# Two sequences of a hybrid decoder layer, alternated in one list of sixteen steps

## The edit

The sixteen pairs go through one list of steps in which the sequences alternate in the middle: (0,0) to (0,4), (1,0), (0,5), (1,1), (0,6), (1,2), (0,7), (1,3) to (1,7), written as (sequence, q). Every step has the regular form of the list, the two steps behind the last pair too. Two scan states and two halos of the convolution are held, one per sequence; keys, index keys and values get twelve slots of a pair each in place of eight. The room for it comes from laying the tiles `WT`, `X_sb`, `Xd_sb`, `yoff_sb` and `t2_sb` over `tmp`, and `rL` over `uT`, with waits for their last readers and writers.

```diff
@@ -140,12 +140,40 @@
 
 def build(nseq=2, nt=16):
     L = nt * 128
-    assert nt % 4 == 0
+    assert nt == 16
     topk = min(256, L // 4)
     assert topk == 256
     ntok = nseq * L
+    assert nseq == 2
     NPS = nt // 2
     NP = nseq * NPS
+    KS = 12
+
+    ahead = 5
+    steps = [(0, q) for q in range(ahead)]
+    for q in range(NPS - ahead):
+        steps += [(1, q), (0, ahead + q)]
+    steps += [(1, q) for q in range(NPS - ahead, NPS)]
+    assert sorted(steps) == [(s, q) for s in range(2) for q in range(NPS)]
+    last_a = steps.index((0, NPS - 1))
+
+    def seq(p):
+        return steps[p][0]
+
+    def qi(p):
+        return steps[p][1]
+
+    def slot(p, q):
+
+        return (NPS * seq(p) + q) % KS
+
+    def row(u):
+
+        return (seq(u // 2) * nt + 2 * qi(u // 2) + u % 2) * 128
+
+    def keys_free(p, done):
+
+        return done[2 * (last_a + 1)] if NPS * seq(p) + qi(p) >= KS else 0
     nc = bass.Bass("TRN2", target_bir_lowering=False)
     es = ExitStack()
 
@@ -257,17 +285,21 @@
     convb32 = take(F32, [1, 1024])
 
     cur[0] = phase_base
-    kT = take(BF16, [128, L])
-    kiT = take(BF16, [128, L])
-    v1 = take(BF16, [128, nt, 192])
+    kT = take(BF16, [128, KS * 256])
+    kiT = take(BF16, [128, KS * 256])
+    v1 = take(BF16, [128, 2 * KS, 192])
     xt = take(F32, [128, 1024])
     xb = take(BF16, [128, 2, 1024])
+    ur_base = cur[0]
     uT = take(BF16, [128, 8, 256])
+    cur[0] = ur_base
+    rL = take(F32, [128, 8, 128])
     qT = [take(BF16, [128, 4, 256]) for _ in range(2)]
     qiT = take(BF16, [128, 2, 256])
     kiraw, kicen, kirs = [take(F32, [128, 256]) for _ in range(3)]
     kisq = kiraw
     xbcT = take(BF16, [128, 8, 259])
+    halo = [take(BF16, [128, 8, 3]) for _ in range(2)]
     sz = [take(F32, [128, 2, 512]) for _ in range(2)]
     S2 = take(F32, [128, 2, L])
     negm = take(BF16, [128, 2, L])
...
@@ -286,23 +318,26 @@
     hn = xb
     hnT = take(BF16, [128, 8, 256])
     r32 = [take(F32, [128, 512]) for _ in range(2)]
+    tmp_base = cur[0]
+    WT = take(BF16, [128, 8, 128])
+    X_sb = take(BF16, [128, 8, 64])
+    Xd_sb = take(BF16, [128, 8, 64])
+    yoff_sb = take(F32, [128, 8, 64])
+    t2_sb = take(F32, [128, 8, 64])
+    tmp_end = cur[0]
+    cur[0] = tmp_base
     tmp = take(F32, [128, 2, 1024])
+    assert cur[0] == tmp_end
     BCT = take(BF16, [128, 4, 256])
     ssd_tok = [take(BF16, [128, 512]) for _ in range(2)]
     Hn_sb = take(F32, [128, 8, 64])
     y_sb = take(F32, [128, 512])
-    H_sb = take(F32, [128, 8, 64])
-    Hbf = take(BF16, [128, 8, 64])
+    H_sb = [take(F32, [128, 8, 64]) for _ in range(2)]
+    Hbf = [take(BF16, [128, 8, 64]) for _ in range(2)]
     aT = take(BF16, [128, 32, 256])
     xs_tok = take(F32, [128, 2, 512])
-    rL = take(F32, [128, 8, 128])
     GT_sb = take(F32, [128, 4, 128])
-    WT = take(BF16, [128, 8, 128])
-    X_sb = take(BF16, [128, 8, 64])
-    Xd_sb = take(BF16, [128, 8, 64])
     B_tok = take(BF16, [128, 2, 256])
-    yoff_sb = take(F32, [128, 8, 64])
-    t2_sb = take(F32, [128, 8, 64])
 
     al = es.enter_context(nc.psum_tensor("al", [128, 2048], F32))
     be = es.enter_context(nc.psum_tensor("be", [128, 2048], F32))
...
@@ -391,29 +427,23 @@
     def cut(stage, p, n):
         return [(stage, p, k) for k in range(n)] if 0 <= p < NP else []
 
-    def first(p):
-        return p < NP and p % NPS == 0
-
     def s_I(p):
-        return cut("I", p, len(units(2 * p % nt)) + len(units(2 * p % nt + 1))) if 0 <= p < NP else []
+        return cut("I", p, len(units(2 * qi(p))) + len(units(2 * qi(p) + 1))) if 0 <= p < NP else []
 
     def s_AT(p):
-        return cut("AT", p, 4 * (p % NPS) + 5) if 0 <= p < NP else []
+        return cut("AT", p, 4 * qi(p) + 5) if 0 <= p < NP else []
 
     def idx_before_at(p):
-        return p if p + 1 >= NP or first(p + 1) else p + 1
+        return min(p + 1, NP - 1)
 
     def normed_before(p):
-
-        more = p + 2 < NP and not first(p + 1) and not first(p + 2)
-        return p + 3 if more else min(p + 2, NP)
+        return min(p + 3, NP)
 
     def turned_before(p):
-
-        return max(p - 1, 0) if p % NPS <= 1 else p - 2
+        return max(p - 2, 0)
 
     def at_before_idx(p):
-        return p - 1 if first(p) else p - 2
+        return max(p - 2, -1)
 
     def s_mix(po, pa):
         o, a, t = cut("O", po, 5), cut("A", pa, 13), cut("O2", po, 2)
@@ -422,25 +452,16 @@
     def s_X(p, lo, hi):
         return cut("X", p, 20)[lo:hi]
 
-    order = []
-    for p in range(NP + 2):
-        pa = p + 1 if p + 1 < NP and not first(p + 1) else -1
-        up, dn = cut("U", p - 2, 16), cut("D", p - 2, 16)
-        if first(p) or p >= NP:
-            order += weave(s_AT(p - 1), weave(up, s_X(p - 1, 0, 10)) + weave(dn[0:8], s_X(p - 1, 10, 19))
-                           + cut("AN", p, 2) + dn[8:16])
-            order += cut("F", p - 2, 1) + s_X(p - 1, 19, 20)
-            order += s_mix(p - 1, p if p < NP else -1)
-            order += s_I(p) + cut("T", p, 1) + cut("AN", pa, 2) + cut("SN", p, 1)
-            order += weave(cut("S", p, 6), s_mix(-1, pa)[0:9]) + s_mix(-1, pa)[9:]
-        else:
-            order += weave(weave(s_I(p), up), s_X(p - 1, 0, 10)) + cut("T", p, 1)
-            both = weave(s_AT(p - 1), dn)
-            h = len(both) // 2
-            order += weave(both[0:h], s_X(p - 1, 10, 19))
-            order += weave(both[h:], cut("AN", pa, 2) + cut("SN", p, 1))
-            order += cut("F", p - 2, 1) + s_X(p - 1, 19, 20)
-            order += weave(cut("S", p, 6), s_mix(p - 1, pa)[0:9]) + s_mix(p - 1, pa)[9:]
+    order = cut("AN", 0, 2) + s_mix(-1, 0)
+    for n in range(NP + 2):
+        up, dn = cut("U", n - 2, 16), cut("D", n - 2, 16)
+        order += weave(weave(s_I(n), up), s_X(n - 1, 0, 10)) + cut("T", n, 1)
+        both = weave(s_AT(n - 1), dn)
+        h = len(both) // 2
+        order += weave(both[0:h], s_X(n - 1, 10, 19))
+        order += weave(both[h:], cut("AN", n + 1, 2) + cut("SN", n, 1))
+        order += cut("F", n - 2, 1) + s_X(n - 1, 19, 20)
+        order += weave(cut("S", n, 6), s_mix(n - 1, n + 1)[0:9]) + s_mix(n - 1, n + 1)[9:]
 
 
 
...
@@ -882,6 +906,7 @@
             if k < 2:
                 act.wait_ge(p_xT, 2 * p + k + 1)
                 act.wait_ge(p_z, 2 * p)
+                act.wait_ge(o_WT, 4 * max(p - 1, 0))
                 e.activation(out=uT[:, :, k * 128:(k + 1) * 128],
                              in_=bb(k).bitcast(BF16).rearrange("p (a b) -> p a b", a=8),
                              func=AF.Copy).then_inc(a_uT, 1)
...
@@ -910,7 +935,7 @@
             elif k <= 9:
                 bank = (3, 0, 1, 3)[k - 6]
                 act.wait_ge(p_xbc, 4 * p + k - 5)
-                act.wait_ge(o_halo, p + 1)
+                act.wait_ge(o_halo, 2 * p + 1)
                 e.activation(out=xbcT[:, 2 * (k - 6):2 * (k - 6) + 2, 3:259],
                              in_=bb(bank).rearrange("p (a b) -> p a b", a=2), func=AF.Copy).then_inc(a_xbc, 1)
                 if k == 7:
...
@@ -1027,6 +1052,7 @@
             if k in (0, 1):
                 act.wait_ge(o_negcs, p + 1)
                 act.wait_ge(o_WT, 2 * u)
+                act.wait_ge(p_z, 2 * min(p + 2, NP))
                 act.wait_ge(p_L, 2 * u + k + 1)
                 for hh in range(4):
                     h = 4 * k + hh
...
@@ -1082,6 +1109,9 @@
                 act.wait_ge(a_r1, 2 * p + 1)
                 e.activation(out=r1, in_=sd1, func=AF.Exp, scale=-0.5).then_inc(a_r1, 1)
                 act.wait_ge(a_r1, 2 * p + 2)
+                act.wait_ge(p_y, 2 * (p + 1))
+                act.wait_ge(p_H, 2 * (p + 1))
+                act.wait_ge(o_H, 2 * (p + 1))
                 for a in range(2):
                     act.wait_ge(d_out[a], 16 * p)
                     e.activation(out=tmp[:, a, :], in_=bb(2 * a, 2), func=AF.Copy,
@@ -1114,6 +1144,9 @@
 
         def stage_F(p, k):
             act.wait_ge(p_dn, 16 * (p + 1))
+            act.wait_ge(p_y, 2 * min(p + 2, NP))
+            act.wait_ge(p_H, 2 * min(p + 2, NP))
+            act.wait_ge(o_H, 2 * min(p + 2, NP))
             for a in range(2):
                 act.wait_ge(o_h1, 2 * (p + 1))
                 e.activation(out=tmp[:, a, :], in_=bb(2 * a, 2), func=AF.Square,
...
@@ -1310,22 +1343,23 @@
                 store(idx)
 
         def stage_A(p, k):
-            if k == 0 and p % NPS == 0:
-                if p == 0:
-                    e.memset(v1[:, :, 64:128], 1.0).then_inc(o_init, 1)
-                pool.wait_ge(a_Hbf, 2 * p)
-                e.memset(flat(H_sb), 0.0).then_inc(o_init, 1)
-                pool.wait_ge(p_yoff, 2 * p)
-                e.memset(flat(Hbf), 0.0).then_inc(o_init, 1)
+            if k == 0 and p == 0:
+                e.memset(v1[:, :, 64:128], 1.0).then_inc(o_init, 1)
+                for s in range(2):
+                    e.memset(flat(H_sb[s]), 0.0).then_inc(o_init, 1)
+                    e.memset(flat(Hbf[s]), 0.0).then_inc(o_init, 1)
```

(79 more changed lines are left out.)

## What the kernel has to compute

```python
for i in range(DEPTH):                                   # DEPTH = 1
    u = rms_norm(h, norm_pre_mix[i])
    proj = u @ w_in[i]
    q, k, v, qi, ki, wi, z, xbc, dt = jnp.split(proj, offsets, axis=-1)
    ...
    attn = sparse_attention(q, k, v, qi, ki, wi, rel_bias)   # score, top 256, attend
    ssd = ssd_mixer(z, xbc, dt, ...)                         # convolution of 4, chunked scan
    mix = jnp.concatenate([attn, ssd], axis=-1) @ w_out[i]
    h = h + rms_norm(mix, norm_post_mix[i])
    f = rms_norm(h, norm_pre_mlp[i]) @ w_mlp_up[i]
    f = jnp.square(jax.nn.relu(f)) @ w_mlp_down[i]
    h = h + rms_norm(f, norm_post_mlp[i])

def block(i):                                            # in sparse_attention, 128 queries
    dots = jnp.einsum("bthd,bsd->bths", qib, k_idx_f) * (IDX_DIM ** -0.5)
    score = jnp.einsum("bth,bths->bts", wb, jax.nn.relu(dots))
    score = jnp.where(causal[None], score, -jnp.inf)
    _, idx = lax.top_k(score, n_sel)                     # n_sel = 256
    ...
```

## Where the time went without the edit

| | |
|---|---|
| time of three runs | 3108.53, 3114.12, 3163.02 us (median 3114.12) |
| profiled execution: span of the slowest core | 3105.5 us (cores 3087.9 to 3105.5 us) |
| mean granted TensorE clock | 0.892 on each die |
| busy: PE, VectorE, ScalarE, GpSimd | 2240.6, 1872.5, 1559.8, 1169.1 us |
| chain that ended last | PE 43%, VectorE 23% (of it the bisection 14%), ScalarE 11%, DMA 9% |

### Its profile

How to read it: one execution, slowest core, us unless ns; L and a number is a source line. 1 busy time by engine, 2 the same in 40 slices (tenths; PEclk the granted TensorE clock), 3 DMA queues, 4 the chain that set the end, 5 groups by cost and what they waited for, 6 DMA issues and landing times.

```text
span 3105.5 us, 46367 instructions; the slowest of 8 cores (3087.9 to 3105.5 us)
## 1 busy us (share of the span) xinstructions
PE 2240.6 (72%) x14573; PEld 1374.0 (44%) x14573; DVE 1872.5 (60%) x3131; ACT 1559.8 (50%) x2719; POOL 1169.1 (38%) x931
## 2 busy tenths in 40 slices
PE   1001759797979788876687979898878787784867
PEld 0000536464545363632435645555454453632525
DVE  1000174758797989989300546577878989989100
ACT  2212555556555565554454555556555555654542
POOL 0221135352625251442322525353535261432433
PEclk9999869898989899898798989898989898897888
DMA  6997426555555353532235655555544543532345
GB/s 182 322 324 263 149 69 204 185 182 190 170 179 174 137 184 115 186 121 102 89 136 177 204 196 192 185 197 180 181 160 160 180 157 130 163 109 82 116 156 197
DMA packets 141040, 526.46 MB, mean 170 GB/s; under 512 B 15361, under 2 KB 18433, under 8 KB 138754
## 3 DMA queue, kind: packets, MB, share of 16 engines
q1 hardware_dynamic: 134210, 498.86, 48.5%
q0 software_dynamic: 6592, 24.64, 2.0%
HBM read 480.45 MB, written 42.99 MB: 169 GB/s over the span
## 4 chain that ended last, share of the span: by engine, by line
PE 43%; DVE 23%; ACT 11%; DMA 9%; issue 7%; POOL 5%; DVEq 0%; SPq 0%; ACTq 0%; POOLq 0%
DVE arena L1245 14%; PE be L801 9%; PE be L523 7%; PE be L788 7%; DMA arena<-w_down 5%; DVE arena L1212 5%; PE be L766 3%; PE al L624 3%; PE be L586 2%; PE al L640 2%; PE al L621 2%; PE be L707 1%; DMA arena<-x 1%; DVE arena L1252 1%; POOL arena L1427 1%
## 5 line engine op out<-in xcount | busy, mean ns | idle before, releaser
L1245 DVE TENSOR_SCALAR_CACHE_REDUCE arena<-arena 128x384 int8<-128x384 f32 (+6 forms) x728 | 1045.6, 1473 | 1.3 <-issue 1.3
L1212 DVE SCALAR_TENSOR_TENSOR arena<-arena 128x512 f32<-128x512 f32 (+3 forms) x320 | 355.9, 1121 | 596.0 <-ACT arena L960 573.9
L788 PE MATMUL be<-arena 128*128 128x256 bf16 x4096 | 506.8, 282 | 21.2 <-ACT arena L1113 18.9
L801 PE MATMUL be<-arena 128*128 128x512 bf16 x2048 | 482.5, 383 | 6.7 <-DMA arena<-wblk 6.2
L973 ACT ACTIVATE arena<-al 128x1024 bf16<-128x1024 f32 x272 | 278.1, 1022 | 373.9 <-PE al L624 246.4
L1427 POOL TENSOR_TENSOR arena<-arena 128x512 bf16<-128x512 f32 x256 | 305.4, 1198 | 423.5 <-ACT arena L1113 423.1
L788 PEld LDWEIGHTS be<-arena 128*128 128x128 bf16 x4096 | 404.7, 101 | 107.6 <-issue 43.4
L801 PEld LDWEIGHTS be<-arena 128*128 128x128 bf16 x2048 | 202.2, 99 | 250.5 <-issue 22.8
L523 PE MATMUL be<-arena 128*128 128x256 bf16 x2048 | 266.5, 295 | 7.0 <-DMA arena<-wblk 5.7
L533 PE MATMUL be<-arena 128*128 128x128 bf16 x256 | 29.5, 304 | 294.0 <-ACT arena L879 268.4
L1113 ACT ACTIVATE arena<-be 128x512 f32<-128x512 f32 x256 | 153.1, 598 | 172.9 <-PE be L788 161.2
(11 more groups left out here) (180 smaller groups left out, 3469.2 us busy)
## 6 DMA issues: line engine op xcount, KB each, us to landing
arena<-wblk SPq DMA_DIRECT2D x752, 512.0 KB, 4.4
arena<-x SPq DMA_DIRECT2D x64, 512.0 KB, 4.3
arena<-w_up SPq DMA_DIRECT2D x8, 2048.0 KB, 34.9
arena<-w_down SPq DMA_DIRECT2D x8, 2048.0 KB, 35.4
out<-arena SPq DMA_DIRECT2D x32, 512.0 KB, 3.0
arena<-w_in SPq DMA_DIRECT2D x8, 1408.0 KB, 20.1
wblk<-arena POOLq DMA_DIRECT2D x20, 512.0 KB, 12.0
wblk<-arena POOLq DMA_DIRECT2D x8, 1024.0 KB, 17.7
```

Of the source, the lines that this page charges most:

```text
L788: mm = e.matmul(out=bb(k % 2)[:, f * 256:(f + 1) * 256], lhsT=wv[:, kc, f * 128:(f + 1) * 128], rhs=hnT[:, kc, :], start=(kc == 0), stop=( ...
L801: mm = e.matmul(out=bb(2 * a + nh), lhsT=aT[:, 4 * fg + f4, a * 128:(a + 1) * 128], rhs=w[:, f4, :], start=(fg == 0 and f4 == 0), stop=(fg ...
L1212: e.scalar_tensor_tensor(out=Sc, in0=rr[n % 2][:, half, 0:wd], scalar=wI[p % 2][:, a, h:h + 1], in1=pert[:, c:c + wd] if h == 0 else Sc, o ...
L1245: e.tensor_scalar(out=junk8[:, a, 0:n], in0=S2[:, a, 0:n], scalar1=thr[:, a:a + 1], scalar2=None, op0=ALU.is_ge, op1=ALU.add, accum_out=cn ...
```

## Timing with the edit

Change in run time: +1.5%.

The changed kernel is slower. On the same chips it takes 3162.21 us (median of four runs, 3155.28 to 3222.53) beside 3138.57 us (3108.53 to 3186.24) for the kernel before. In some executions four or all eight of the cores show a lower granted clock and the time is some per cent longer, so every ratio here leaves these out: it is 1.0151, with a 95% interval of 1.012 to 1.0182, about 47 us.

The account below looks back on a forecast made before the run. It took each step to last as long as the longer of TensorE's walk and VectorE's scores and bisection. Pairing +32, running ahead -45 and the end -38 summed to -51 us: 3063 us, within 3018 to 3108.

Parts of the forecast that it names:

- The border step: Start of sequence 1: the 219 us step in another form, where VectorE works 7 us, is removed; (1,0) then takes 163 us.
- The longer side stays long: Seven alternated pairs: heavy bisection meets light attention, then the reverse; 1223 us before, 1255 after, 32 us worse.
- TensorE's step as 139 + q + 6 x (q of the step before): Estimated TensorE step length in us, attention adding some 6 us per unit of q; 163, 170, 177, 184 for TensorE-bound steps.
- About 15 us each, 45 together: Behind three VectorE-bound steps, four to ten of sixteen MLP blocks and scan work run before the bisection ends, saving 45 us.
- Take in about 38: Behind the last bisection the list opens with MLP up blocks; TensorE's idle 75 us there absorb about 38 us.
- Copies and waits of the laid-over tiles: Extra halo copies and waits on laid-over tiles give back about 0 to 5 us.
- The stated way to a slower end: New waits of laid-over tiles stall ScalarE or GpSimd by 8 us in each of 16 steps; time about 3190 us.

## Looking back

### Why the prediction was wrong

The main cause of the slowdown is the alternation itself. With the sequences put one after the other again, and everything else of the change kept, the kernel took 3076.44 us, 0.9892 of the time before; the alternation turns that gain of about 34 us into a loss of 47. The kernel works in steps of one pair, q = 0 to 7 in each sequence, and attention and bisection both grow with q. In a sequential list the attention of pair q-1 and the bisection of pair q stand in the same step and grow together: TensorE's walk and VectorE's bisection ended within 7 us of each other for q = 5, 6 and 7. Alternated, a long bisection stands beside a short attention and then a short bisection beside a long attention. TensorE reached the end of its list 20, 34 and 47 us ahead of the three long bisections, and had work for 20, 13 and 14 us of these; it then walked the long attentions (82 and 93 us for the last two) in steps whose own bisection ended some 70 us ahead of the end of the step. With 13 bisection rounds in place of 26 in both kernels, so that no bisection bounds a step, the seven pairs of the alternated part took 1188 us against 1191: the loss there was gone. A small part is clock: for the same matmuls of these pairs TensorE was busy for 994 us alternated, at a granted clock of 0.86, and for 982 us sequential, at 0.89.

Of the 85 us that alternation cost in these seven pairs (1184 to about 1269), 34 could be won back without undoing the pairing: putting the MLP up blocks ahead of the scores in the three light steps, those of (1,1), (1,2) and (1,3) behind a long bisection, brought 1269 down to 1235, since ScalarE no longer stood 30.0 us at a rectification in front of evictions that TensorE needed, and the scores behind the bisection took 8 to 14 us instead of 14 to 30. That order was not run on the sequential list, so what it is worth there is open. The Trainium skill ("Perfetto Trace Analysis", section "Optimization Strategy") says of kernels with several regimes that "performance may be improved by interleaving those regimes"; here it was the other way, +85 us, because neighbouring steps already held both regimes.

The prediction did see that alternation pairs long with short, and priced it; what failed are the sizes of three terms. Point by point:

- **The border step.** The prediction said that the 219 us step in another form goes away and that its pair costs 163 us. It went, for 167 us in the alternated list. In the sequential one it fell to 185, worth about 35 us. This step held.
- **"The longer side stays long."** Right in kind. The heavy steps were forecast at 170, 191 and 200 us and took 171, 188 and 207, 5 us more in sum; the same seven pairs before were put at 1223 us and measured 1219.
- **TensorE's step as 139 + q + 6 x (q of the step before).** This failed. It gave 170, 177 and 184 us for (1,1), (1,2), (1,3); with the bisections halved these steps took 177, 184 and 194. The slope was taken from the busy time of matmuls, 1.3 us per block for two of the three lines of attention. But the attention phase lasts longer than its matmuls: 93 us for (0,7), with TensorE busy for 75, the MLP down matmuls included. With the bisections halved it grew from 66 us for (0,4) to 95 us for (0,7), 29 us where the slope gave 18. With the 4 us by which (1,0) was longer, this is 28 us of the miss.
- **"About 15 us each, 45 together" for running ahead behind the three long bisections.** This failed too. Against the lengths without a bisection, the light steps gained 13, 3 and 2 us (164, 181, 192), 18 together: 27 us of the miss. The count of MLP blocks that run ahead, four to ten of sixteen, was right: when the long bisection ended TensorE had done ten in (1,1) and six each in (1,2) and (1,3), and ScalarE had evicted eight, four and four. What failed is their worth: in (1,2) and (1,3) the other twelve, with the scores woven between them, took until 33 and 34 us after its end (1672 and 2061), and the long attention began only then.
- **"Take in about 38" at the end.** This failed whole. The stretch behind the last bisection took 223 us against 224. The MLP up blocks did start earlier, at 2916, 25 us ahead of the bisection's end. But taken out of the attention they cost 36 to 40 us by themselves and shorten it by only 15 to 18: the last attention began 15 us behind the bisection instead of 3, and lasted 93 us instead of 108. Woven in they had filled TensorE's gaps at less than half of their own length; in the kernel before, 99 of the 103 us of that phase are busy.
- **Copies and waits of the laid-over tiles, "about 0 to 5", left out of the sum.** Right. The steps (0,2), (0,3), (0,4) last 147, 150 and 160 us in both kernels. The stated way to a slower end, stalls from these waits, is not what happened.

The sum of the prediction was 32 - 45 - 38 = -51 us. In its terms the runs give +51 for the seven pairs (where it had -13; the 64 us between are 28 + 27 + 5 + 4 from above) and -1 for the end (where it had -38), and the last heavy step was 5 us longer, its bisection 150 us instead of 143. Three sizes were off, all in the same direction.

The first window below is the last attention of the kernel before, with MLP up, MLP down and scan woven in; the second is the end of its last heavy step, from the end of the MLP work to the end of the bisection; columns are stretch, us, busy PE, PEld, DVE, ACT, POOL, granted clock, DMA:

```profile
2886.00:2989.00 103.00, 99.11 (x615) 54.81 (x614) 0.00 (x0) 56.53 (x93) 42.84 (x39) 0.99 0.45 148
2812.00:2881.00 69.00, 20.32 (x136) 12.29 (x136) 64.17 (x86) 26.88 (x46) 20.59 (x12) 0.66 0.19 69
```

The second line is where the 38 us were to be won. TensorE is idle for 49 of the 69 us, but until 2858 its list still holds the convolution of the pair and the transposes behind the norms of the output projection, for which it waits 19 us on ScalarE, so only the last 26 us before the attention were open, and the MLP up blocks of the changed kernel started 25 us ahead of the bisection's end. The first line is why even those brought nothing: what was to be moved ran there at less than half of its own length.

### What to carry to other kernels

Before regimes are interleaved, lay the engines' walks beside each other step by step, in the list order and with the offset of the software pipeline: a stage that lags by one step may already cover the heavy stage of the next pair, and then alternation takes them apart. Price work that is to be moved by what its removal saves where it stands (here 15 to 18 us of 36 to 40), not by its own length. And a look-ahead is only as long as the shortest in-order queue on its path: one waiting eviction holds all that stand behind it.

### What the runs showed of the hardware that was not expected

- An attention phase of 31 score blocks with MLP down woven in takes 90 to 93 us with TensorE busy for 73 to 75 us; with the sixteen MLP up blocks woven in as well it takes 103 to 105 us with TensorE busy for 99 to 101 us. From first to last matmul the phases of (1,7) take 92 to 93 and 108 to 110 us.
- VectorE's two-column operations between two bisection rounds mostly take 0.16 us but sometimes over 2 us. In the trace of the changed kernel's slowest core 147 of the 1092 take over 0.4 us, and every one of these overlaps a GpSimd operation and ends 15 to 24 ns behind the end of one; of the other 945 a tenth overlap one. They read two tensors; the comparisons of a round read one, and those of one width stay within 16 ns of each other whether GpSimd works or not. So the trace reads as VectorE waiting for GpSimd to finish; no run took the GpSimd operation away. The bisection of (0,7) lasted 149 us where 26 rounds at the usual 5.27 us would be 137; twelve stretched operations make up the 12 us. A piece of the timeline (start, us, engine, line):

```profile
1555.67 2.35 POOL L1468 TENSOR_TENSOR arena<-arena 128x1024 f32<-128x1024 f32 x1
1555.91 2.13 DVE L1285 TENSOR_TENSOR arena<-arena 128x2 f32<-128x2 f32 x1 [0.17 <-DVE arena L1281]
```
